# A hybrid attention and RG-LRU block: activations also passed turned, the norm applied after the projections, V computed turned, and tail weights kept in one float32 pass

### What does this kernel compute?

```python
def rms_norm(x, w):
    return x * rsqrt(mean(x * x, axis=-1) + NORM_EPS) * w

h = rms_norm(x, pre_norm_w)                       # x: (1, 1024, 1024)
z = h @ w_in + b_in                               # (1, 1024, 9232)
q, k, v, f_logit, gate_a, x_r, gate_r, mg_a, mg_r = split_columns(z)

c = cumsum(log_sigmoid(f_logit))                  # 16 heads of 64
s = q @ k.T * HEAD_DIM ** -0.5 + c[t] - c[s]      # causal
y_a = (softmax(s) @ v * silu(gate_a)) @ w_branch_a

xc = causal_depthwise_conv(x_r, conv_w, conv_b)   # 4 taps
r, i = sigmoid(xc @ rg_wa + rg_ba), sigmoid(xc @ rg_wx + rg_bx)   # 16 blocks of 64
a = exp(-8 * r * softplus(-rg_lambda))
hs = scan(h = a * h + sqrt(1 - a * a) * i * xc)
y_r = (hs * silu(gate_r)) @ w_branch_r

m = sigmoid(mg_a) * y_a + sigmoid(mg_r) * y_r
out = x + rms_norm(m @ w_out, post_norm_w)
```

### Which lines change?

The host passes x a second time, turned (xt). Its rows, times the pre-norm weight of their channel, are split straight into h_hi and h_lo, and the norm factor of each token is applied when a product leaves PSUM: as a row `rv` (the factor, zero on padding) for x_r, k and the turned V, as a column for the first values and the chunks. Sums of squares still come from x. The first four heads of V stay token by token; the other twelve are computed as six tiles like k, with channels on partitions, and then turned on TensorE. x_r and k of the first round come first, row block by row block, behind ten matmuls of zeros. The convolution gets its bias as a constant with a correction at the first tokens. 1/sum of the softmax is turned and applied after p·v. GpSimd keeps no elementwise work. The chunks are spread over the rounds in another order, and in round 1 k comes ahead of x_r. In the tail three slabs of w_r, all eight of w_a and half of w_out are no longer split: one float32 matmul replaces the three float32r ones. The rings grow to 7 and 6 slabs, and y_R is now merged ahead of y_A.

```diff
...
+V_FIRST = 4
+V0_TILES, V0_COLS = 3, V_FIRST * HD + HEADS
+
+AFTER_XR = {1: ("gr", 0), 2: ("q", 1), 4: ("ma", 0)}
+AFTER_K = {1: ("ga", 0), 2: ("gr", 1), 3: ("ga", 1), 4: ("ma", 1), 5: ("mr", 0), 6: ("mr", 1)}
...
+R_SPLIT = 5
+W_SPLIT = 4
+WARM = 10
...
+WHOLE = sorted([FIRST["wr", k] for k in range(R_SPLIT, KT)] + [FIRST["wa", k] for k in range(KT)])
+
+RING_LO, RING_HI = 7, 6
+
+W_OUT_AFTER = [FIRST[job] for job in (("wa", 2), ("wa", 3), ("wr", 7), ("wa", 4))]
...
-                sy.dma_start(pre_row, pre_w).then_inc(s_pre, 16)
-                for k in range(TT):
-                    sy.dma_start(x_sb[k], x[TILES[k]]).then_inc(s_x[k], 16)
-                    for n, tile in enumerate(SLAB_AFTER):
-                        if tile == k:
-                            load(n)
-                for n in range(3, RING):
+                load(0)
+                for kt in range(KT):
+                    sy.dma_start(h_lo_f[:, kt, :], xt[kt]).then_inc(s_xt[kt], 16)
+                    if kt == 0:
+                        load(1)
+                for n in range(2, 5):
+                    load(n)
+                for t in range(TT):
+                    sy.dma_start(x_sb[t], x[t]).then_inc(s_x[t], 16)
+                for n in range(5, RING):
...
-                    pool.wait_ge(s_i, i + 1)
-                    nc.gpsimd.tensor_tensor(i_t[:, :], i_t[:, :], xc[:, :], ALU.mult).then_inc(s_ix, 1)
-                    pool.wait_ge(s_ix, 2 * i + 1)
-                    nc.gpsimd.tensor_tensor(i_t[:, :], i_t[:, :], valid_b[:, :], ALU.mult).then_inc(s_ix, 1)
...
+                def first_values_hi(t):
+                    first_values_full(act, t)
+                    act.wait_ge(s_rstd, 1)
+                    nc.scalar.activation(v_st[:, :, t, 0:HD], v0_full(t), ACT.Copy, scale=st8[:, 3, t:t + 1]).then_inc(s_v0hi, 1)
...
+                def h_high(kt):
+                    act.wait_ge(s_xt[kt], 16)
+                    nc.scalar.activation(h_hi[:, kt, :], h_lo_f[:, kt, :], ACT.Copy, scale=par("pre", kt)).then_inc(s_hhi, 1)
...
+                def values_scaled(i):
+                    finished(dve, ("v", i))
+                    dve.wait_ge(s_pt, 4 * (i - 1))
+                    nc.vector.tensor_tensor(probs[:, :], ps_b[:, :], rv[:, :], ALU.mult).then_inc(s_vst, 1)
...
+                def h_low(kt):
+                    dve.wait_ge(s_hhi, kt + 1)
+                    nc.vector.scalar_tensor_tensor(h_lo[:, kt, :], h_lo_f[:, kt, :], par("pre", kt), h_hi[:, kt, :].bitcast(f32),
+                                                   ALU.mult, ALU.subtract).then_inc(s_hlo, 1)
...
+                    nc.vector.tensor_tensor(xpad[:, PAD:], ps_a[:, :], rv[:, :], ALU.mult).then_inc(s_xrz, 1)
...
+                def keys_scaled(i):
+                    finished(dve, ("k", i))
+                    if i:
+                        dve.wait_ge(s_rg, 4 * i - 1)
+                    nc.vector.tensor_tensor(kk[:, :], ps_b[:, :], rv[:, :], ALU.mult).then_inc(s_kk, 1)
...
+                def gated_input(i):
+
+                    dve.wait_ge(s_i, i + 1)
+                    nc.vector.tensor_tensor(i_t[:, :], i_t[:, :], xc[:, :], ALU.mult).then_inc(s_ix, 1)
...
-                    nc.vector.scalar_tensor_tensor(x_sb[k], x_sb[k], st8[:, 3, k:k + 1], pre_b if k else ps_s[:, :], ALU.mult, ALU.mult).then_inc(s_xn, 1)
...
+                def pair_scaled(i):
+
+                    dve.wait_ge(s_osum, 2 * i + 2)
+                    nc.vector.tensor_tensor(half[:, 0:P], half[:, 0:P], half[:, P:2 * P], ALU.add).then_inc(s_o, 1)
+                    dve.wait_ge(s_o, 2 * i + 1)
+                    dve.wait_ge(s_rt, i + 1)
+                    nc.vector.tensor_tensor(half[:, 0:P], half[:, 0:P], rinv_turned(i), ALU.mult).then_inc(s_o, 1)
...
-                def normalise(u):
-                    dve.wait_ge(s_exp, u + 1)
-                    nc.vector.reciprocal(rinv[:, u:u + 1], rs[:, u:u + 1]).then_inc(s_rinv, 1)
-                    dve.wait_ge(s_rinv, u + 1)
-                    nc.vector.tensor_scalar(probs[:, :], probs[:, :], rinv[:, u:u + 1], None, ALU.mult).then_inc(s_norm, 1)
...
+                nc.vector.tensor_tensor(rv[:, :], ps_x[:, :], valid_f, ALU.mult).then_inc(s_rv, 1)
...
-                def values(quarter, k):
-
-                    n = FIRST["v", quarter]
-                    job = quarter * PAIRS + k
-                    tiles, cut = KT // 2, 2 * P
-                    pe.wait_ge(s_hlo, TT)
-                    if k >= 2:
-                        pe.wait_ge(s_vlo, job - 1)
-                    for half_bank in range(2):
-                        t = v_pair(k).start + half_bank
-                        dst = v_bank(k)[:, half_bank * cut:(half_bank + 1) * cut]
-                        tok = slice(t * P, (t + 1) * P)
-                        for kt in range(KT):
-                            whi, wlo = slab(n + kt // tiles)
-                            cols = slice((kt % tiles) * cut, (kt % tiles + 1) * cut)
-                            mm(dst, h_hi[:, kt, tok], whi[:, cols], start=(kt == 0), stop=False)
-                            mm(dst, h_hi[:, kt, tok], wlo[:, cols], start=False, stop=False)
-                            last = mm(dst, h_lo[:, kt, tok], whi[:, cols], start=False, stop=(kt == KT - 1))
-                            if k == PAIRS - 1 and half_bank == 1 and (kt % tiles == tiles - 1 or kt == KT - 1):
-                                last.then_inc(s_used, 1)
-                    if k < PAIRS - 1:
-                        last.then_inc(s_v, 1)
...
+                def turn_values(i):
+                    pe.wait_ge(s_vst, i - 1)
+                    for g in range(2):
+                        for t in range(4):
+                            b = 4 * g + t
+                            last = nc.tensor.transpose(turned_bank(g)[:, t * P:(t + 1) * P], probs[:, b * P:(b + 1) * P], ident[:, :])
+                        last.then_inc(s_vt, 1)
...
-                def turn_x(k):
-                    pe.wait_ge(s_xn, k + 1)
-                    if k >= 2:
-                        pe.wait_ge(s_hlo, k - 1)
-                    for b in range(KT):
-                        last = nc.tensor.transpose((ps_a, ps_b)[k % 2][:, b * P:(b + 1) * P], x_sb[k][:, b * P:(b + 1) * P], ident[:, :])
-                    last.then_inc(s_xt, 1)
...
+                pe.wait_ge(s_warm, 1)
+                for _ in range(WARM):
+                    mm(ps_s[:, 0:2 * P], half[:, 0:P], half[:, :], start=True, stop=True)
+                for kt in range(KT):
+                    tile_part("xr", 0, ps_a, kt, kt + 1)
+                    tile_part("k", 0, ps_b, kt, kt + 1)
+                pe.wait_ge(s_const, 6)
+                for t in range(3):
+                    first_values(t)
+                pe.wait_ge(s_rcols, 1)
+                pe.wait_ge(s_v0lo, 2)
+                for t in range(TT):
+                    last = nc.tensor.transpose(ps_x[:, t * P:(t + 1) * P], rstd_cols[:, t, :], ident[:, :])
+                last.then_inc(s_rturn, 1)
+                for t in range(3, TT):
+                    first_values(t)
...
+                for i in range(2, CT):
...
+                    pe.wait_ge(s_o, 2 * (i - 1))
...
+                    turn_values(i)
...
+                        pe.wait_ge(s_kk, i + 1)
+                        tile_part("v", i + 1, ps_b, 0, KT // 4)
+                        if second in TURNED:
+                            turn_chunk(second)
+                        tile_part("v", i + 1, ps_b, KT // 4, KT)
...
+                def branch_r(k0, k1):
 
                     for kt in range(k0, k1):
-                        if kt == CT - 1:
-                            pe.wait_ge(s_ulo, 4 if name == "wr" else 3)
+                        n = FIRST["wr", kt]
+                        if n in WHOLE:
+                            pe.wait_ge(w_in_sem[n % RING_LO], 16 * (n // RING_LO + 1))
+                            pe.wait_ge(s_ur, kt + 1)
+                            passes = ((gate_r_f, w_lo_f[:, n % RING_LO, :]),)
                         else:
-                            pe.wait_ge(s_ulo, 1 if name == "wr" else 2)
-                        whi, wlo = slab(FIRST[name, kt])
-                        for p, (z, w) in enumerate(((u_hi, whi), (u_hi, wlo), (u, whi))):
+                            pe.wait_ge(s_ulo, 1)
+                            whi, wlo = slab(n)
+                            passes = ((ur_hi, whi), (ur_hi, wlo), (gate_r, whi))
+                        for p, (z, w) in enumerate(passes):
                             for b in range(2):
                                 cols = slice(b * BANK, (b + 1) * BANK)
-                                last = mm(dst[:, cols], z[:, kt, :], w[:, cols], start=(kt == 0 and p == 0), stop=(kt == KT - 1 and p == 2))
+                                last = mm(ps_b[:, cols], z[:, kt, :], w[:, cols], start=(kt == 0 and p == 0), stop=(kt == KT - 1 and p == len(passes) - 1))
```

(251 more changed lines are left out.)

1215 lines of the change are left out of this document (534 added, 681 removed).

### What does the profiler show before the change?

One profiled execution on the slowest core, in us unless ns is written; L12 is line 12 of the kernel. 1 busy time (PEld: TensorE's weight loads), 2 busy tenths in 40 slices (PEclk: granted clock), 3 DMA queues, 4 the chain that ended last, 5 costly groups with the idle time before them and its releaser, 6 DMA issues. The chain is left out here.

```text
span 527.0 us, 6351 instructions; the slowest of 8 cores (504.2 to 527.0 us)
## 1 busy us (share of the span) xinstructions
PE 478.3 (91%) x2460; PEld 404.7 (77%) x2460; DVE 350.8 (67%) x428; ACT 303.5 (58%) x377; POOL 103.2 (20%) x91
## 2 busy tenths in 40 slices
PE   4899999979989999999799999998999999699265
PEld 2799887768867899888588998876899988477144
DVE  4676567829753982558759824873994556888982
ACT  5464536943859396238576661557495438768331
POOL 1024020420004002100040040002201201533630
PEclk9988888878878899999899999999999999989659
DMA  7903318841281120211911202176111212988101
GB/s 219 313 1 113 115 40 247 222 107 42 68 285 53 43 81 1 85 43 61 306 40 41 80 6 81 42 164 236 48 41 40 86 40 71 315 266 305 45 37 41
DMA packets 17468, 58.87 MB, mean 112 GB/s; under 512 B 2749, under 2 KB 2749, under 8 KB 17438
## 3 DMA queue, kind: packets, MB, share of 16 engines
q1 hardware_dynamic: 14482, 51.98, 30.4%
q0 software_dynamic: 2800, 6.40, 4.8%
q10 hardware_dynamic: 156, 0.08, 0.1%
HBM read 53.87 MB, written 0.72 MB: 104 GB/s over the span
## 5 line engine op out<-in xcount | busy, mean ns | idle before, releaser
L748 DVE TENSOR_TENSOR w_lo<-w_lo_f,w_hi 128x1024 fp32r<-128x1024 f32 (+2 forms) x73 | 91.5, 1269 | 33.9 <-ACT w_hi L398 33.4
L398 ACT ACTIVATE w_hi<-w_lo_f 128x1024 fp32r<-128x1024 f32 (+2 forms) x81 | 82.4, 1046 | 28.6 <-DMA w_lo_f<-in_slabs 24.9
L1209 PE MATMUL ps_x<-w_lo,h_hi 128*128 128x256 f32 x192 | 54.3, 283 | 0.0
L1210 PE MATMUL ps_x<-w_hi,h_lo 128*128 128x256 f32 x192 | 54.3, 283 | 0.0
L1208 PE MATMUL ps_x<-w_hi,h_hi 128*128 128x256 f32 x192 | 54.3, 283 | 0.0
L933 DVE TENSOR_REDUCE mx<-ps_s 128x1 f32<-128x1024 f32 x16 | 19.5, 1218 | 39.7 <-PE ps_s L1237 39.5
L1145 PE MATMUL ps_a<-h_hi,w_hi 128*128 128x512 f32 x128 | 42.7, 417 | 1.3 <-DVE w_lo L748 1.3
L1145 PE MATMUL ps_b<-h_hi,w_hi 128*128 128x512 f32 x128 | 42.4, 413 | 0.0
L1145 PE MATMUL ps_a<-h_lo,w_hi 128*128 128x512 f32 x128 | 41.4, 406 | 0.0
L1145 PE MATMUL ps_a<-h_hi,w_lo 128*128 128x512 f32 x128 | 41.4, 406 | 0.0
L1145 PE MATMUL ps_b<-h_lo,w_hi 128*128 128x512 f32 x128 | 41.2, 404 | 0.0
(11 more groups left out here) (256 smaller groups left out, 1128.0 us busy)
## 6 DMA issues: line engine op xcount, KB each, us to landing
w_lo_f<-in_slabs SPq DMA_DIRECT2D x78, 512.0 KB, 5.3
k_hi<-k_hi POOLq DMA_DIRECT2D x16, 256.0 KB, 6.8
h_lo_f<-in_slabs SPq DMA_DIRECT2D x4, 1024.0 KB, 8.1
xc<-in_x SPq DMA_DIRECT2D x2, 512.0 KB, 5.6
p_t_f<-in_x SPq DMA_DIRECT2D x2, 512.0 KB, 14.0
merge<-in_b_merge POOLq DMA_DIRECT2D x2, 512.0 KB, 5.5
w_lo_f<-in_slabs SPq DMA_DIRECT2D x2, 408.0 KB, 8.0
xpad<-in_x SPq DMA_DIRECT2D x1, 512.0 KB, 4.3
```

The costliest lines, as they stand in the source:

```text
L398: nc.scalar.activation(w_hi[:, m % RING_HI, 0:width(m)], w_lo_f[:, m % RING_LO, 0:width(m)], ACT.Copy).then_inc(s_whi, 1)
L748: nc.vector.tensor_tensor(w_lo[:, m % RING_LO, 0:width(m)], w_lo_f[:, m % RING_LO, 0:width(m)], w_hi[:, m % RING_HI, 0:width(m)].bitcast(f ...
L1209: mm(dst, h_hi[:, kt, tok], wlo[:, cols], start=False, stop=False)
L1210: last = mm(dst, h_lo[:, kt, tok], whi[:, cols], start=False, stop=(kt == KT - 1))
```

### How fast was the old version?

| what | before |
| --- | --- |
| time, median of 3 (range) | 516.31 us (515.69 to 516.35) |
| profiled execution, its eight cores | 504.2 to 527.0 us |
| span on the page (core 7) | 527.0 us, granted TensorE clock 0.912 |
| other cores' granted clock | 0.921 to 0.975 |
| TensorE matmul busy | 478.3 us, 91% |
| VectorE busy | 350.8 us, 67% |
| ScalarE busy | 303.5 us, 58% |
| GpSimd busy | 103.2 us, 20% |
| V after the first quarter | 3 groups of 192 matmuls, 128x256 |
| slab low parts on VectorE | 73, mean 1269 ns |
| slab high parts on ScalarE | 81, mean 1046 ns |
| probabilities scaled by 1/sum (VectorE) | 16, 12.1 us |
| x tiles scaled by the norm (VectorE) | 8, about 1.28 us each |
| TensorE idle 26 to 440 us | 13.3 us |

### What did the forecast say?

TensorE was taken to bound the kernel, 478 of 527 us busy. Start 11, V 8 and tail 15, minus 6 for float32 matmuls, sum to 28 us less: 489 us predicted, range 472 to 508.

### What happened to the run time?

New time over old: 0.9549, so faster.

The changed kernel took 493.75 us (median of 4 runs, 491.93 to 494.88) against 516.33 us of the kernel before beside it: a ratio of 0.9549, 95% interval 0.9511 to 0.9586, so 4.5% less; the medians are 22.6 us apart. The experiments ran on two chips, so each is compared with a run on its own chip or by its ratio to the kernel before beside it.

A forecast was written before the change was run, and what follows sets the result against it.

The forecast's parts named there:

- the start: Start of the kernel: host-turned x lets matmuls begin near 8 us and removes 64 transposes; 8 to 14 us less, say 11.
- computing V turned: V projections: six turned tiles cost 65.5 us against 75 to 87 us, less 6 us for 48 transposes; gain about 8 us.
- the tail: After the last heads: earlier last recurrence, no GpSimd slowing the scan, last products overlapping the merge; about 15 us less.
- float32 matmuls: Tail products: 22 in w_a and w_r and 8 in w_out cost about 6 us more than split ones.
- GpSimd slows the scan: Last recurrence in the tail: GpSimd would no longer slow the scan; part of the tail's 15 us, not sized alone.
- The ten matmuls of zeros ahead of the first projection: Start of the kernel: they run before the operands land and cost nothing.
- The feared waits in the rounds: Six rounds: turning V and scaled evacuations on VectorE add 5 us of waits each, giving about 522 us; slower 0.08.

### Why was the prediction right in its time, and wrong in some of its parts?

The forecast was 489 us: 11 us less at the start, 8 from computing V turned, 15 in the tail, and 6 more for float32 matmuls. Measured were 493.75 us, 22.6 less than before, and 488.2 us in a later measurement. The direction and the range held, but that the sum comes so near is partly luck: the start brought 5.6 us instead of 11, the rounds 3.0 where V was to bring 8, and the tail 14.2 instead of 9 net of the float32 matmuls.

**The main cause is that eleven of the sixteen slabs of w_r and w_a are no longer split.** With all sixteen split again and everything else of the change kept, the kernel took 504.9 us (0.976 of the kernel before, measured beside it) where the unaltered change took 488.2 us (0.945) on another chip, and its tail, from the last score to the end, was 58.6 us against 42.4; the kernel before has 56.1. So with the order changed, and GpSimd without work in the tail, but every slab of w_r and w_a split, nothing of the tail's gain was left. TensorE does not gain by it: a float32 matmul costs it more. What goes is work of the engines that it waited for. In its last 56 us the kernel before kept VectorE busy for 40 us, and TensorE idle for 21.6 us; after, 19 us of 42, and 7.0 us. The run shows one placing of the splits. In it TensorE waits 4.7 us for the merge, which stands behind low parts of w_out on VectorE, so a better placing might lose less, by this wait up to 4.7 us of the 16.7; none was tried.

**The tail: right in size, wrong in its reason.** The forecast put 15 us down to the last recurrence, which TensorE waited 10.3 us for, to GpSimd's absence and to overlap. Net of the float32 matmuls it expected 9 us, and 14.2 came. But the recurrence alone, moved ahead of the last head's softmax in the kernel before, gave nothing: 519.0 against 516.9 us, ratio 1.003 (0.9995 to 1.0065). On VectorE it pushed the last row maximum back by 7 us, and TensorE waited 5.9 us for that head's exponential instead and 3.5 us longer for the merge. A wait that ends last on a loaded engine is not a price: behind it stood the whole queue of that engine. In the changed kernel the order is worth something: with the last recurrence put back behind the last head's output on VectorE the time rose by 5.2 us, to 493.4 us, with one wait of 5.5 us for the gated state.

That GpSimd slows the scan was read rightly. In the kernel before, the last scan ran beside a subtraction on GpSimd and took 6.47 us; after, with GpSimd idle, it takes 2.29 us. Before (core 7), then after (core 5):

```profile
490.05 5.47 POOL L385 TENSOR_TENSOR h_lo<-h_lo_f,h_hi 128x2048 fp32r<-128x2048 f32 x1
491.20 6.47 DVE L923 TENSOR_TENSOR_SCAN xpad<-xc_hi_f,xc_lo_f 128x1024 f32<-128x1024 f32 x1
```

```profile
448.39 2.29 DVE L864 TENSOR_TENSOR_SCAN xpad<-xc_hi_f,xc_lo_f 128x1024 f32<-128x1024 f32 x1
```

In the kernel before with the recurrence early, the scan is fast too (2.29 us), but GpSimd's next subtractions run beside the merge, whose two additions then take 2.49 and 4.28 us instead of 0.69. No run takes GpSimd's work away alone, so its share of the tail's gain stays open. With its work on VectorE and all slabs of w_r and w_a split there was no gain, as said above.

**The float32 matmuls: right, by a sum that was a little off.** The forecast halved the pace of the start, 1.88 us for one float32 matmul, to 0.94 us, and put down 6 us for 30 of them; against three split ones at 0.23 us its own figures give 7.5 us. In the changed kernel the last eight took this, on core 5:

```profile
478.94 7.03 PE L1498 MATMUL ps_b<-h_lo_f,p_t_f 128*128 128x512 f32 x16
```

Two records each, 0.88 us, against three of 0.23 us for the split form: 0.2 us more each, 6 us for 30, so the 6 us stand. The Trainium skill, page "FP8 and Floating Point Precision", section "TensorE Precision Notes", gives true FP32 four passes through the array; 0.88 over 0.23 is 3.8, so the trace nearly agrees.

**V: wrong, this is a term that was mis-sized.** The forecast priced a 256-column matmul of V at 0.13 to 0.15 us, by dividing a window of 20 us by the 132 of them in it, at most less one gate's 12 matmuls. But the window has 152 records: the 20 others, at 0.23 us, leave 15.4 us and 0.117 us for each of V's. The timeline of the kernel before has their starts; three rows of core 0:

```profile
175.74 0.28 PE L1208 MATMUL ps_x<-w_hi,h_hi 128*128 128x256 f32 x1
...
176.09 0.28 PE L1208 MATMUL ps_x<-w_hi,h_hi 128*128 128x256 f32 x1
...
178.50 0.28 PE L1210 MATMUL ps_x<-w_hi,h_lo 128*128 128x256 f32 x1
```

From the first to the last there are 23 steps in 2.76 us, 0.12 us each, so 576 of them cost 69 us. The turned V has as many columns, in 288 matmuls of 512 that cost 65.5 us, and 48 transposes at 0.11 us, 5.5 us, come on top: 71 us. By this estimate turning V saves no TensorE time, it costs 2 us; on core 0 TensorE's busy time between the first and the last score went from 332.7 to 335.0 us. The stretch from the first to the last score became 3.0 us shorter all the same: on core 0 TensorE's idle time in it fell from 11.9 to 8.1 us. No run changed V alone, so what of the 3 us is its doing stays open.

**The start: 5.6 us came of 11.** The first projection began at 11.1 us and not near 8, only 1.2 us ahead of before, on the slowest core. TensorE then waited 3.5 us more, for the low part of the first slab of k, which is loaded between the first and the second row block of the turned x, and 0.8 us for that second block; on core 0 the granted clock was 0.62 from 10.9 to 20 us. The 64 transposes of x, at 0.11 us when the pace is full, are 7 us, and they did go. Measured again, the first score came at 98.1 us, 7.2 us ahead of the 105.3 us of before; there the first projection of core 0 began at 8.7 us and its granted clock was 0.94 from 10.9 to 20 us, with TensorE busy for 3.8 of these 9.1 us against 7.8. How much of the miss is clock and how much the arrival of slabs and x was not parted.

**The ten matmuls of zeros ahead of the first projection: right, they cost nothing.** Without them the kernel took 487.6 us against 488.2 beside it. They make the first pairs take 0.7 us instead of 1.2, but on core 0 TensorE then waits 3.7 us for the second row block of x, until 17.8 us, and the first score comes at 98.1 us with them and at 97.9 us without (medians of the cores).

**The feared waits in the rounds did not come.** Waits of 5 us a round, which would have made the kernel slower, were named as a danger. VectorE's work did grow between the first and the last score, from 240 to 255 us on core 0, and fell elsewhere, so that it has 341 us after against 351 (slowest cores). But TensorE is idle for only 0.3 us of the 240 us from 160 to 400 us.

### What carries over to other kernels?

Before believing the longest wait, sum the work that the engine it names has in that stage: if that engine is loaded, moving one item may only move the wait, and the way out is to give it less to do, even at more TensorE time. Look also at what the other engines do beside the moved item. Where TensorE idles for operands that are made by splitting, one float32 matmul at 0.2 us more than three float32r ones can be worth far more than it costs. Price a matmul by the distance between starts in a timeline, not by a window's count with other work in it.

### What did the runs show of the hardware?

GpSimd's elementwise work slows some of VectorE's. In the tail of the kernel before, core 7, the same addition of 512 columns took 2.88 us while GpSimd worked and 0.69 us when it had ended:

```profile
501.68 0.69 DVE L1098 TENSOR_TENSOR merge<-ps_a,merge 128x512 f32<-128x512 f32 x1 [1.76 <-PE ps_a L1406]
502.40 2.88 DVE L1101 TENSOR_TENSOR merge<-merge 128x512 f32<-128x512 f32 x1
...
505.93 0.69 DVE L1101 TENSOR_TENSOR merge<-merge 128x512 f32<-128x512 f32 x1
```

```profile
500.22 4.52 POOL L385 TENSOR_TENSOR h_lo<-h_lo_f,h_hi 128x2048 fp32r<-128x2048 f32 x1 [4.69 <-ACT h_hi L693]
```

The slow addition ends 0.5 us after GpSimd's subtraction does. Both its inputs are in SBUF. The instruction just ahead of it has one input in PSUM (ps_a) and took 0.69 us, though GpSimd was working. The Trainium skill, page "SBUF — State Buffer", section "SBUF: two separate sides", says that the pair of ports which the two engines share is locked for a whole instruction, not divided; the trace agrees.

The same kernel measured 493.75 us the first time and 488.21 us the second, with the kernel before at 516.33 and 517.63 us beside it. The first time the cores' mean clocks were 0.952 to 0.970, the second time 0.978 to 0.984. The kernel before showed no such difference in its times; why the changed one does was not settled.
